# The opening of a retention and long-convolution layer: filter angles on two engines, weights in two loads, three stages moved

**Profile.** How to read it: one execution, slowest core, us unless ns; L and a number is a source line. 1 busy time by engine, 2 the same in 40 slices (tenths; PEclk the granted TensorE clock), 3 DMA queues, 4 the chain that set the end, 5 groups by cost and what they waited for, 6 DMA issues and landing times.

```text
span 999.0 us, 15583 instructions; the slowest of 8 cores (993.5 to 999.0 us)
## 1 busy us (share of the span) xinstructions
PE 923.1 (92%) x5074; PEld 449.0 (45%) x5074; DVE 530.3 (53%) x1105; ACT 395.9 (40%) x696; POOL 85.5 (9%) x107
## 2 busy tenths in 40 slices
PE   4659998999789789999997999999999999999996
PEld 1224454354334336554553444444444444444485
DVE  5882756888786686445684655532122222222234
ACT  3774667441660343554537444332113111131112
POOL 5723100000010101000000200200000000000000
PEclk9868999999999989999999999999999999999999
DMA  9991671290097634972230897699410002100023
GB/s 168 228 156 57 143 181 41 53 193 1 2 126 106 84 45 70 143 101 69 75 128 11 155 206 146 139 171 167 72 53 11 32 27 69 43 11 33 32 69 111
DMA packets 76071, 93.10 MB, mean 93 GB/s; under 512 B 3192, under 2 KB 54072, under 8 KB 75738
## 3 DMA queue, kind: packets, MB, share of 16 engines
q0 software_dynamic: 47952, 45.88, 32.8%
q1 hardware_dynamic: 28042, 46.23, 15.1%
HBM read 123.29 MB, written 14.68 MB: 138 GB/s over the span
## 4 chain that ended last, share of the span: by engine, by line
PE 77%; DVE 11%; ACT 5%; issue 4%; DMA 2%; DVEq 0%; ACTq 0%; SPq 0%; POOLq 0%
PE ps L851 23%; PE ps L862 8%; PE ps L805 7%; PE ps L543 6%; PE ps L686 5%; PE ps L871 4%; PE ps L832 4%; PE ps L679 3%; PE ps L821 3%; PE ps L519 2%; DMA arena<-w_ada 1%; PE ps L618 1%; DVE arena L1360 1%; DVE arena L1235 1%; DVE arena L1390 1%
## 5 line engine op out<-in xcount | busy, mean ns | idle before, releaser
L851 PE MATMUL ps<-arena 128*128 128x512 bf16 x1056 | 228.9, 379 | 0.0
L851 PEld LDWEIGHTS ps<-arena 128*128 128x128 bf16 x1056 | 103.3, 98 | 125.6 <-issue 1.7
L1625 DVE TENSOR_TENSOR arena<-ps,arena 128x512 bf16<-128x512 f32 x66 | 45.7, 692 | 165.0 <-PE ps L851 165.0
L1153 ACT ACTIVATE arena<-ps 128x512 f32<-128x512 f32 x66 | 39.3, 595 | 145.9 <-PE ps L851 145.5
L543 PE MATMUL ps<-arena 128*128 128x512 bf16 x352 | 86.1, 393 | 8.0 <-ACT arena L988 7.8
L805 PE MATMUL ps<-arena 128*128 128x512 bf16 x384 | 89.2, 383 | 0.0
L862 PE MATMUL ps<-arena 128*128 128x512 bf16 x352 | 76.3, 379 | 0.0
L1142 ACT ACTIVATE arena<-arena 128x512 f32<-128x512 f32 x40 | 25.2, 630 | 110.5 <-DVE arena L1601 96.3
L686 PE MATMUL ps<-arena 128*128 128x512 bf16 x288 | 68.8, 389 | 0.0
L1601 DVE SCALAR_TENSOR_TENSOR arena<-ps,sm,arena 128x512 f32<-128x512 f32 x40 | 30.0, 749 | 69.3 <-PE ps L862 57.6
L805 PEld LDWEIGHTS ps<-arena 128*128 128x128 bf16 x384 | 37.6, 99 | 44.5 <-issue 2.8
(11 more groups left out here) (229 smaller groups left out, 1317.6 us busy)
## 6 DMA issues: line engine op xcount, KB each, us to landing
arena<-w_f POOLq DMA_DIRECT2D x10, 1024.0 KB, 34.7
arena<-xT SPq DMA_DIRECT2D x4, 2048.0 KB, 20.9
arena<-w_ada POOLq DMA_DIRECT2D x16, 512.0 KB, 9.4
arena<-w_in POOLq DMA_DIRECT2D x8, 1024.0 KB, 18.0
arena<-xT SPq DMA_DIRECT2D x24, 256.0 KB, 9.3
x1s<-arena SPq DMA_DIRECT2D x24, 256.0 KB, 7.4
arena<-w_ada POOLq DMA_DIRECT2D x4, 1024.0 KB, 38.6
arena<-fts SPq DMA_DIRECT2D x8, 512.0 KB, 4.9
```

Of the source, the lines that this page charges most:

```text
L851: ins = pe.matmul(ps, lhsT=w[cb][:, k, c:c + 128], rhs=HT[t][:, k, :], start=k == 0, stop=k == 7)
L1153: act.activation(out=SA[ch % 2], in_=B["fa", t, ch], func=AF.Silu).then_inc(A.sem, 1); A("fa", t, ch)
L1625: v.tensor_tensor(out=UT[:, ch, :], in0=B["fb", t, ch], in1=SA[ch % 2], op=ALU.mult).then_inc(V.sem, 1); V("ut", t, ch)
```

**Timings so far.**

- time, median of 3 runs: 1002.03 us (1000.43 to 1003.36)
- the profiled execution's own time: 1000.54 us
- span of the profiled execution, slowest core: 999.0 us (cores 993.5 to 999.0)
- busy: PE, DVE, ACT, POOL: 92%, 53%, 40%, 9%
- DVE busy of 10 us, from 10, 20, 30, 40, 50, 60, 70 us on: 7.58, 7.28, 8.74, 7.51, 10.00, 7.47, 3.93
- granted TensorE clock in the same stretches: 1.00, 1.00, 1.00, 0.66, 0.82, 0.67, 0.51

**Computes.**

```python
def hyena_filters(L, w1, b1, w2, b2, w3, freq):          # for L = 256 and L = 1024
    z = jnp.concatenate([t, jnp.cos(bands * ang), -jnp.sin(bands * ang)], axis=-1)
    h = jnp.sin(freq * (z @ w1 + b1))
    h = jnp.sin(freq * (h @ w2 + b2))
    h = (h @ w3).reshape(L, HY_ORDER, 2, HY_WIDTH)
    h = h * jnp.exp(-t * jnp.abs(deltas))[:, None, None, :]
    ...
    k = k / jnp.sum(jnp.abs(k), axis=0, keepdims=True)

def trunk_layer(x, ...):
    h = rmsnorm(x, norm1) * (1 + scale1) + shift1        # shift1, scale1 from silu(c) @ w_ada + b_ada
    proj = h @ w_in                                      # its columns hu feed the convolution
    ...
```

**Change tried.** The angle's first pass moves from VectorE (`z`) to ScalarE (`zu`), with bias and factor folded beforehand (`pbf`); VectorE keeps the two rounding passes (`zr`), and the sine is a stage of its own (`zs`). The stages of neighbouring blocks stand interleaved in the list, with double buffers. The weights' sign copy `pwo` and the mask become stages, and the first filter products wait for less. The two absolute values of a tile and order become one instruction of twice the width. `sums` of the short filter moves from tile 5 to tile 9; the long filter's row copies `srow` move behind all eight `h`. `WHU` is loaded in two parts, the 512 columns that are used first ahead. SyncE waits for the fourth modulation load ahead of the first `FTS` and then of the "oth" tokens. The square of the first own token tile waits for the last VectorE angle pass rather than for the mask.

```diff
 def stage_order():
-    o = [("z", 1, 0), ("z", 1, 1), ("z", 2, 0), ("z", 1, 2), ("z", 2, 1), ("z", 2, 2), ("win", 0), ("win", 1)]
+    o = [("z", 1, 0), ("zu", 1, 0), ("z", 1, 1), ("zu", 1, 1), ("zr", 1, 0), ("zs", 1, 0), ("z", 1, 2), ("zr", 1, 1), ("zu", 1, 2), ("zs", 1, 1), ("z", 2, 0), ("zr", 1, 2), ("zu", 2, 0),
+         ("zs", 1, 2), ("z", 2, 1), ("zr", 2, 0), ("zu", 2, 1), ("zs", 2, 0), ("z", 2, 2), ("pwo",), ("zr", 2, 1), ("zu", 2, 2), ("zs", 2, 1), ("zr", 2, 2), ("zs", 2, 2), ("mask",),
+         ("win", 0), ("win", 1)]
...
-        if i == 5:
+        if i == 9:
             o += [("sums", "c", 0), ("sums", "c", 1)]
...
-    o += [("mod1",)] + [("h", "own", k) for k in range(4)] + [("srow", "s", 0), ("srow", "s", 1)] + [("h", "own", k) for k in range(4, 8)]
+    o += [("mod1",)] + [("h", "own", k) for k in range(8)] + [("srow", "s", 0), ("srow", "s", 1)]
...
     def tensor_program(pe):  # eo
                 if o == 0 and s == 0:
-                    pe.wait_ge(V.sem, V["mask"])
+                    if i == 0:
+                        pe.wait_ge(V.sem, V["mask"])
+                    if i % 4 == 0:
+                        pe.wait_ge(A.sem, A["zs", 2, i // 4])
+                elif (i, o, s) == (0, 0, 1):
+                    pe.wait_ge(V.sem, V["pwo"])
...
     def scalar_program(act):
+        def zu(layer, b):
+            w, n, i = ZW[b], 64 * layer, ZTURN.index((layer, b))
+            act.wait_ge(P.sem, P["z", layer, b])
...
+            act.activation(out=MLU[i % 2][0:n, 0:w], in_=B["z", layer, b][0:n, 0:w], func=AF.Identity, bias=pbf[layer - 1][0:n, :], scale=pfq[0:n, :]).then_inc(A.sem, 1); A("zu", layer, b)
...
         def eo(i, o):
             n = 2 * i + o
-            for s in range(2):
-                act.wait_ge(V.sem, V["eo", i, o, s])
-                if n >= 2 and s == 0:
-                    act.wait_ge(V.sem, V["mx", (n - 2) // 2, n % 2])
-                act.activation(out=ABE[(n % 2) * 2 + s], in_=EO[o][2 * i + s], func=AF.Abs).then_inc(A.sem, 1); A("abs", i, o, s)
+            act.wait_ge(V.sem, V["eo", i, o, 1])
+            if n >= 2:
+                act.wait_ge(V.sem, V["mx", (n - 2) // 2, n % 2])
+            act.activation(out=ABE[n % 2], in_=EO2[o][i], func=AF.Abs).then_inc(A.sem, 1); A("abs", i, o)
...
                 elif t == "own" and k == 0:
-                    act.wait_ge(V.sem, V["mask"])
+                    act.wait_ge(V.sem, V["zr", 2, 2])
...
     def vector_program(v):
-        def z(layer, b):
...
-            v.tensor_scalar(out=MLU[0:n, 0:w], in0=B["z", layer, b][0:n, 0:w], scalar1=(pb1 if layer == 1 else pb2)[0:n, :], scalar2=pfq[0:n, :], op0=ALU.add, op1=ALU.mult).then_inc(V.sem, 1); V("zu", layer, b)
...
+        def zr(layer, b):
+            w, n, i = ZW[b], 64 * layer, ZTURN.index((layer, b))
+            u, r = MLU[i % 2][0:n, 0:w], MLR[i % 2][0:n, 0:w]
+            v.wait_ge(A.sem, A["zu", layer, b])
+            v.tensor_scalar(out=MLK[i % 2][0:n, 0:w], in0=u, scalar1=MAGIC, scalar2=None, op0=ALU.add).then_inc(V.sem, 1); V("zk", layer, b)
...
+            v.scalar_tensor_tensor(out=r, in0=MLK[i % 2][0:n, 0:w], scalar=-MAGIC, in1=u, op0=ALU.add, op1=ALU.subtract).then_inc(V.sem, 1); V("zr", layer, b)
...
     def gpsimd_program(pool):
-        pool.dma_start(out=WHU, in_=weights(win_d, 2048, 1536)).then_inc(L_whu.sem, 16); L_whu("all")
+        for i, (c0, w) in enumerate(((1024, 512), (0, 1024))):
+            pool.dma_start(out=WHU[:, :, c0:c0 + w], in_=weights(win_d, 2048 + c0, w)).then_inc(L_whu[i].sem, 16); L_whu[i]("all")
...
     def sync_program(sp):
         xt("own")
+        sp.wait_ge(L_wa[3].sem, L_wa[3][3])
+        spectra(0, 0)
         xt("oth")
-        spectra(0, 0)
         spectra(0, 1)
```

More of the change, by code:

```diff
@@ L254 @@
 ZW = (512, 512, 256)
-ZR_BEFORE = {(2, 0): (1, 1), (1, 2): (1, 0), (2, 1): (1, 2), (2, 2): (2, 0)}
+ZTURN = ((1, 0), (1, 1), (1, 2), (2, 0), (2, 1), (2, 2))
 INVERSE = ((0, 0), (1, 4), (0, 4), (1, 0))
@@ L342, in lay_out @@
     G1 = SM[:, 384:400].rearrange("p (a b) -> p a b", a=8)
-    EPSC = SM[:, 400:401]; pfq = SM[:, 401:402]; nsgn = SM[:, 402:403]
+    EPSC = SM[:, 400:401]; pfq = SM[:, 401:402]; pbf = [SM[:, 632:633], SM[:, 633:634]]; nsgn = SM[:, 402:403]
     lg = SM[:, 403:411]; lgs = SM[:, 411:415]
@@ L382, in lay_out @@
     FTC = bf(104448, 512); FTS = [bf(22016, 2048), bf(24064, 2048)]
-    MLU = fl(60928, 512); MLK = fl(61952, 512); MLR = [fl(62976, 512), fl(64000, 512)]
+    MLU = [fl(60928, 512), fl(56832, 512)]; MLK = [fl(61952, 512), fl(57856, 512)]; MLR = [fl(62976, 512), fl(64000, 512)]
     H1 = [fl(65024, 512), fl(66048, 512)]
@@ L388, in lay_out @@
     DLT = fl(7680, 512); WINB = [fl(8704, 512), fl(9728, 512)]
-    ABE = [bf(3584 + 512 * i, 512) for i in range(4)]
+    EO2 = [[bf(base + 1024 * i, 1024) for i in range(10)] for base in (46592, 69120)]
+    ABE = [bf(3584 + 1024 * i, 1024) for i in range(2)]
     BSB = {("c", 0): [fl(11776, 512), fl(12800, 512)], ("c", 1): [fl(11776, 512), fl(12800, 512)], ("s", 0): [fl(11776, 512), fl(12800, 512)],
@@ L438, in lay_out @@
     L_wa = [Loads("wa%d" % i) for i in range(4)] + [Loads("wb%d" % i) for i in range(2)]
-    L_whu = Loads("whu"); L_x = {t: Loads("x_" + t) for t in SETS}
+    L_whu = [Loads("whu%d" % i) for i in range(2)]; L_x = {t: Loads("x_" + t) for t in SETS}
     L_tf = Loads("tf"); L_ti = Loads("ti"); L_tc = Loads("tc"); L_rc = Loads("rc")
@@ L460, in z @@
                 pe.wait_ge(L_pw2.sem, L_pw2["all"])
-                pe.wait_ge(A.sem, A["z", 1, b])
+                pe.wait_ge(A.sem, A["zs", 1, b])
                 pe.matmul(ps[:, 0:w], lhsT=PW2, rhs=H1[b % 2][0:64, 0:w], start=True, stop=True).then_inc(P.sem, 1)
@@ L537, in hu @@
             pe.wait_ge(*B.free("hu", t, ch))
-            if t == "own" and ch == 8:
-                pe.wait_ge(L_whu.sem, L_whu["all"])
+            if t == "own" and ch in (8, 0):
+                pe.wait_ge(L_whu[ch == 0].sem, L_whu[ch == 0]["all"])
             for k in range(8):
@@ L899, in table, with zs @@
                 loaded.append(name)
-        def z(layer, b):
-            w = ZW[b]
+        def zu(layer, b):
+            w, n, i = ZW[b], 64 * layer, ZTURN.index((layer, b))
+            act.wait_ge(P.sem, P["z", layer, b])
+            if i == 0:
+                act.wait_ge(V.sem, V["pbf"])
+            if i >= 2:
+                act.wait_ge(V.sem, V["zr", *ZTURN[i - 2]])
+            act.activation(out=MLU[i % 2][0:n, 0:w], in_=B["z", layer, b][0:n, 0:w], func=AF.Identity, bias=pbf[layer - 1][0:n, :], scale=pfq[0:n, :]).then_inc(A.sem, 1); A("zu", layer, b)
+            B.emptied("act", "z", layer, b)
+        def zs(layer, b):
+            w, i = ZW[b], ZTURN.index((layer, b))
             act.wait_ge(V.sem, V["zr", layer, b])
@@ L906, in z @@
                     act.wait_ge(P.sem, P["z", 2, b - 2])
-                act.activation(out=H1[b % 2][0:64, 0:w], in_=MLR[(b + 1) % 2][0:64, 0:w], func=AF.Sin, scale=-TWO_PI).then_inc(A.sem, 1)
+                act.activation(out=H1[b % 2][0:64, 0:w], in_=MLR[i % 2][0:64, 0:w], func=AF.Sin, scale=-TWO_PI).then_inc(A.sem, 1)
             else:
-                act.activation(out=H2T[:, b * 512:b * 512 + w], in_=MLR[b % 2][:, 0:w], func=AF.Sin, scale=-TWO_PI).then_inc(A.sem, 1)
-            A("z", layer, b)
+                act.activation(out=H2T[:, b * 512:b * 512 + w], in_=MLR[i % 2][:, 0:w], func=AF.Sin, scale=-TWO_PI).then_inc(A.sem, 1)
+            A("zs", layer, b)
         def decay():
@@ L1179, in scalar_program @@
         act.wait_ge(V.sem, V["ones"])
-        stages = dict(z=z, decay=decay, win=win, eo=eo, srow=srow, kd=kd, sq=sq, rms=rms, h=h, hu=hu, cv=cv, trp=trp, trc=trc, fwd=fwd, cfwd=cfwd,
+        stages = dict(zu=zu, zs=zs, decay=decay, win=win, eo=eo, srow=srow, kd=kd, sq=sq, rms=rms, h=h, hu=hu, cv=cv, trp=trp, trc=trc, fwd=fwd, cfwd=cfwd,
                       tables=tables, kvo=kvo, so=so, q=proj("q", QT), k=proj("k", KT), v=proj("v", VT), sg=proj("sg", SG, AF.Silu), kv=kv, cstate=cstate,
@@ L1189, in vector_program @@
     def vector_program(v):
[L1190 to L1194, removed]
-            v.tensor_scalar(out=MLU[0:n, 0:w], in0=B["z", layer, b][0:n, 0:w], scalar1=(pb1 if layer == 1 else pb2)[0:n, :], scalar2=pfq[0:n, :], op0=ALU.add, op1=ALU.mult).then_inc(V.sem, 1); V("zu", layer, b)
-            B.emptied("dve", "z", layer, b)
-            v.wait_ge(V.sem, V["zu", layer, b])
-            v.tensor_scalar(out=MLK[0:n, 0:w], in0=MLU[0:n, 0:w], scalar1=MAGIC, scalar2=None, op0=ALU.add).then_inc(V.sem, 1); V("zk", layer, b)
-            v.wait_ge(V.sem, V["zk", layer, b])
[L1200 to L1210, removed]
@@ new lines, in zr @@
+        def zr(layer, b):
[3 more added lines that the diff above has]
+            v.tensor_scalar(out=MLK[i % 2][0:n, 0:w], in0=u, scalar1=MAGIC, scalar2=None, op0=ALU.add).then_inc(V.sem, 1); V("zk", layer, b)
+            v.wait_ge(V.sem, V["zk", layer, b])
+            if i >= 2:
```

(18 more changed lines are left out.)

**Effect.** Faster: a run takes 1.0% less time than it did.

| | before | after |
|---|---|---|
| median of 4 runs, us | 1002.69 (1000.43 to 1003.60) | 991.84 (989.73 to 994.18) |
| the profiled execution's own time, us | 1000.54 | 994.18 |
| its span, slowest core (core 5 both times), us | 999.0 | 992.6 |
| mean span of the eight cores, us | 996.1 | 989.5 |

The kernel became faster by about 1%: the ratio is 0.990, 95% interval 0.9879 to 0.9921, which is 7.9 to 12.1 us. The profiled pair differs by only 6.4 us; the profiled execution after is the slowest of its four and that before lies close to the fastest of its own, so the profile shows the smaller part of what the runs show. In two of the experiments most executions had one die at a lower clock over the whole program; those two are read by their undisturbed executions and by the cores of an undisturbed die.

The account below looks back on a forecast made before the run. Until about 75 us TensorE waits for VectorE and ScalarE building filters, so shortening this stretch moves everything behind it. Four terms of 5, 1, 1 and 1 us sum to 8 us, nearly all passing on: 994 us, range 988.5 to 1001.

Parts of the forecast that it names:

- that condition: Ahead of the projection: the 3 MB weight load took 67.1 us; without its split an earlier start would find no weights.
- angle blocks shared between two engines: Angle blocks: VectorE's 0.81 us first pass moves to ScalarE beside the other two passes, and waits shrink; 5 us.
- one wide absolute value for two: Filter stage: twenty pairs may save ScalarE some 5 us, but VectorE's multiplications hold the stage; 1 us at its end.
- sums later: 3.54 us of TensorE sums leave the middle of the filter stage but return ahead of the own tokens' norm; net 1 us.
- row copies behind the modulated tiles: Between the modulated tiles: row copies of 1.04 us, with the issue around them, leave the chain; 1 us.
- How much passes on: From the opening to the kernel's end: nearly all 8 us pass on, as later loads are triggered by compute moving with them.
- The strongest way to the other side: Other half's tokens load later, beside the second weight part; if ScalarE stops for them and modulation weights come late, 1004 us.

**Why the prediction was right, and which of its terms were off.**

**The main cause.** Ahead of the first large products two limits ended within a few microseconds of each other: ScalarE's last modulated tile at 75.9 to 77.4 us, and the landing of the 3 MB of projection weights, which held the projection until 71.8 to 75.1 us. The change moved both: the tiles ended at 64.8 to 69.0 us, and the first megabyte landed at 52 to 57 us. With the loads put back alone the kernel took 0.9971 of the time before (0.9941 to 1.0002), with TensorE idle for 12.47 us on the weights; with the loads changed alone, 1.0025 (0.9981 to 1.0068); with both, 0.990 (0.9879 to 0.9921). The prediction gave 994 us, range 988.5 to 1001, and said that without the split of the weights an earlier start would find none; the kernel took 991.84 us, and the run with the loads put back showed that condition.

**The sum held, its terms did not.** The prediction summed four terms to 8 us. The first spectra product, the first large product behind the projection, came as the mean of the eight cores at 79.75 us before and at 71.7 after, 8.1 us earlier. That the sum came out is luck: two terms were too large by 2.2 us together, and two too small by 2.4.

| term | predicted, us | measured, mean of the cores, us | by |
|---|---|---|---|
| angle blocks shared between two engines | 5 | 3.7 | first filter tile at 24.1 before, 20.4 after (20.2 with the loads put back) |
| one wide absolute value for two | 1 | 0.1, with all else in that stretch | first filter tile to the norm's logarithm 41.6 before, 41.5 with the sums put back |
| sums later | 1 | 1.5 | the same stretch, 41.5 with the sums put back, 40.0 with them moved |
| row copies behind the modulated tiles | 1 | 2.9 | eight tiles in 8.2 before, 5.3 after, 8.0 with the copies put back |
| sum | 8 | 8.2 | |

- *Angle blocks.* The prediction read the chain of waits as VectorE's for nearly the whole way from 7.36 us to the first filter tile at 23.81, and took VectorE's first passes, with some waits, off it: 5 us. VectorE held 8.6 of those 16.5 us. The step that failed is the overlap: on core 5's chain VectorE's part fell by 6.1 us, but 1.7 us of TensorE's products and 1.3 us of ScalarE's passes came onto it instead, and issue and gaps shrank by 0.6, which leaves 3.7.
- *Absolute values.* The prediction took one of double width to save ScalarE some 5 us in all; two of 619 ns became one of 1047 ns, 0.19 us a pair and below 4 us in all, and the busy time fell by only 2.3 us over the same stretch. It saw that VectorE held the filter stage; of the one microsecond counted at its end 0.1 is seen, with all else that changed there, and no run undid this part by itself.
- *Sums.* The mechanism was right in both directions. With the sums put back in the middle of the filter stage TensorE waited 4.0 us and then spent 3.5 us on them, and in the kernel before VectorE's multiplications stopped from 44.9 to 47.8 us meanwhile (core 5). With the sums behind the last tile their 3.57 us stand ahead of the norm, and ScalarE's logarithm waited 3.3 us for it. What the move is worth depends on TensorE's granted clock. From the first filter tile to the logarithm, seven cores of the changed kernel took 40.1 to 40.5 us at a clock of 0.50 to 0.53 from 50 to 55 us, which makes the move worth the predicted 1 us or a little more; core 6, at 1.00, took 37.1. With the sums in the middle the same stretch took 41.5 to 41.8 us on all 24 cores of three traces, whether the clock was 0.50 or up to 1.00 in that window. So the move took a stop out of the filter stage and put TensorE's speed onto the path.
- *Row copies.* The step that failed counted ScalarE's 1.04 us and a little issue. VectorE has its two products of these rows between the fourth and the fifth tile too, in order: with the copies put back it waits 1.38 us for ScalarE's copies and then spends 1.28 us, 2.7 us together, and ScalarE waits for VectorE's fifth tile. The eight tiles took 2.7 us longer, so the stop is both engines' turns, nearly three times the copies.

**How much passes on.** The prediction let nearly all of the 8 us pass on to the end. Of the 8.1 us at the first spectra product, 6.2 are left at the modulation products near 120 us (mean of the cores, 125.5 us before, 119.3 after), and 6.5 at the end (mean span of the cores, 996.1 and 989.5). On core 5 the second spectra block took 4.71 us on the chain in place of 3.36, at a granted clock of 0.52 from 80 to 85 us; 1.35 us are seen there. The wait for the modulation weights near 122 us kept its length, 13.62 us beside 14.04, since that load is issued behind a product that moved with it (at 128.96 us before, 121.76 after). The medians differ by 10.85 us, more than the profiled pair's 6.4; why the runs gain more than the profiled pair isn't settled. One candidate, not tested, is the clock: in the profiled execution one core of eight reached the logarithm before 60 us, in the trace with the loads put back four did, and in that with SyncE's order put back five.

**The strongest way to the other side** was a late load of the other half's tokens. It is real, but lies behind the present limit. On core 6 of the changed kernel the logarithm started at 57.05 us, 3.3 to 4.2 us ahead of the other cores; ScalarE's timeline there:

```profile
75.36 1.67 ACT L986 ACTIVATE arena<-arena 128x512 f32<-128x512 f32 x3 [4.75 <-DMA arena<-xT]
```

and TensorE's:

```profile
77.60 4.38 PE L527 MATMUL ps<-arena 128*128 128x512 bf16 x12 [1.11 <-DMA arena<-fts]
```

ScalarE (first row) waits 4.75 us for those tokens and TensorE (second row) 1.11 us for the second spectra table. A core that gets through the opening faster than the others meets the next limit, the loads that end near 75 us.

**What to carry to other kernels.**

Where compute and a load end at nearly the same time, neither alone is worth shortening: time both ends on every core, change both, and look for the third that ends next. A stage that stands in order on two engines costs the sum of their turns, not its busy time on one. TensorE work that moves to the end of a path costs what the clock makes of it there, so compare the same stretch on every core. Work moved off one engine saves that engine's time only until the chain of dependences becomes the limit, so count the chain's steps before dividing the work.

**What the runs showed of the hardware.**

The same sums and norm took nearly twice the time on some cores. The windows of the changed kernel, core 5 (busy us and count of PE, PEld, DVE, ACT, POOL, then granted TensorE clock, DMA share, GB/s):

```profile
35.00:40.00 5.00, 1.11 (x4) 0.26 (x3) 2.67 (x6) 4.45 (x8) 3.65 (x6) 0.70 1.12 148
40.00:45.00 5.00, 4.66 (x40) 1.63 (x40) 5.00 (x11) 2.86 (x5) 1.27 (x1) 0.50 1.15 162
45.00:50.00 5.00, 5.00 (x42) 1.53 (x40) 5.00 (x13) 5.00 (x8) 3.28 (x3) 0.50 1.17 175
50.00:55.00 5.00, 5.00 (x43) 1.77 (x42) 5.00 (x11) 5.00 (x7) 3.86 (x4) 0.50 1.06 230
```

and core 6:

```profile
35.00:40.00 5.00, 1.08 (x3) 0.18 (x2) 2.67 (x6) 4.50 (x7) 3.28 (x6) 0.66 1.10 145
40.00:45.00 5.00, 4.96 (x41) 1.63 (x40) 5.00 (x13) 3.35 (x5) 0.91 (x1) 0.50 1.15 164
45.00:50.00 5.00, 4.41 (x55) 1.72 (x54) 5.00 (x11) 5.00 (x8) 3.86 (x4) 0.82 1.15 171
50.00:55.00 5.00, 4.41 (x58) 3.04 (x55) 5.00 (x11) 4.29 (x6) 3.77 (x3) 1.00 1.06 222
```

On both TensorE was busy for 1.1 of 5 us up to 40 us, and the clock fell to 0.50, the 1.2 GHz level. TensorE was then busy for 4.66 of the 5 us from 40 to 45 on core 5 and for 4.96 on core 6. On core 6 the clock rose after that and stood at 1.00, the 2.4 GHz level, from 50 to 55 us; on core 5 it did not. So the sums took 1.94 us on core 6 and 3.57 on core 5, and the norm 1.11 and 2.06. The logarithm came 4.1 us apart; core 6 had been 0.8 us ahead at the first filter tile, and the other 3.3 us arose on the way. Which cores get there early changes between executions: the logarithm came before 60 us on one core of eight here, on four with the loads put back and on five with SyncE's order put back.

Two queues at once slow each other's loads: the first weight megabyte, issued by GpSimd, took 51.9 to 57.5 us from issue to landing with the other half's tokens loading beside it on SyncE's queue, and 45.1 to 49.2 us with those held back; the slowest of the four modulation loads ahead of it took 45.9 to 51.6 us and 36.7 to 40.9. The Trainium skill, "DMA: Bandwidth & Descriptors", section on queues, rings and completion order, says that each DMA engine takes packets in turn from the queues that have work; these landings agree.
